# The last expert visit's results added in PSUM to the tokens' second rows, in a streaming encoder step

### Which function is being tuned?

```python
def hier_moe(h, ...):                       # top-1 of 4 groups, then top-2 of its 4 experts
    ...
    gates = jnp.sum(jax.nn.one_hot(e_id, N_EXPERTS, dtype=f32) * e_w[..., None], axis=1)
    hid = jax.nn.silu(jnp.einsum("td,edf->tef", t, w_gate)) * jnp.einsum("td,edf->tef", t, w_up)
    hid = hid * gates[..., None].astype(hid.dtype)
    out = jnp.einsum("tef,efd->td", hid, w_down)
...
    x = x + gate2 * hier_moe(h, ...)
...
return rmsnorm(x, final_norm_g), ...
```

### What does the change do?

The last visit is taken out of the loop on GpSimd and VectorE, and its results are not scattered. The DRAM rows are filled with zeros early in the kernel, so that a row that was never written reads as zero. SyncE loads the rows once the second last visit's scatter, the last visit's gate and up products and its last weight transfer are done; the tiles go to the slots of the gate and up weights, in six transfers with rows as stored in place of twelve. TensorE transposes the last visit's place matrix, and for each tile adds in PSUM the second rows (times the identity) and the last visit's results (times the transposed place matrix). VectorE adds the first rows to this, multiplies by gate 2 and adds the residual over all 2048 columns; GpSimd does none of it.

```diff
-        yrow = at(0, 6, D)
+        yrow = [at(o, D) for o in (EB, EB + D, EB + 2 * D, EB + 3 * D, 2 * SLOT, 2 * SLOT + D)]
+        PmT = at(3 * SLOT, TOK)
@@ SyncE
             sp.wait_ge(routed, 1)
-            ye_rows = ye_d.rearrange("(r h) (k n) -> r h k n", h=2, k=2)
             for j in range(3):
                 for c in range(2):
                     r = c * TOK + OFF[j]
-                    for h in range(2):
-                        sp.dma_start(yrow[0:NT[j], 2 * j + c, :].rearrange("q (k h n) -> q h k n", k=2, h=2)[:, h],
-                                     ye_rows[r:r + NT[j], h]).then_inc(x_in[j], 16)
+                    sp.dma_start(yrow[2 * j + c][0:NT[j]], ye_rows[r:r + NT[j], :]).then_inc(x_in[j], 16)
@@ GpSimd
-            pool.dma_start(conv_prompt[0, 0], csto[0:3, :]).then_inc(cs_stored, 16)
-            pool.dma_start(conv_sample[0, 0], csto[3:6, :]).then_inc(cs_stored, 16)
+            pool.dma_start(conv_prompt[0, 0], csto[0:3, :]).then_inc(side_stored, 16)
+            pool.dma_start(conv_sample[0, 0], csto[3:6, :]).then_inc(side_stored, 16)
+            pool.wait_ge(side_stored, 32)
+            step(pool.memset(csto, 0.0))
+            for k in range(5):
+                pool.dma_start(ye_rows[P * k:P * k + P, :], csto).then_inc(side_stored, 16)
...
+            with pool.Fori(0, last_visit) as i:
...
+                scatter(i)
+                pool.wait_ge(scattered, 16 * i + 16)
+                pool.sem_inc(Ye_free, 1)
+
+            pool.wait_ge(Xe_in, 16 * last_visit + 32)
+            pool.wait_ge(slot_used[A1], last_visit + 23)
+            pool.wait_ge(slot_in[W1], 16 * last_visit + 256)
             pool.sem_inc(routed, 1)
-            pool.wait_ge(tail_in, 48)
-            for j in range(3):
-                pool.wait_ge(x_in[j], 80)
-                add_rows(pool, step, j, slice(0, POOL_COLS)).then_inc(xf_pool, 1)
-            pool.wait_ge(cs_stored, 32)
@@ ScalarE
             def vnorm():
-                act.wait_ge(cs_stored, 32)
+                act.wait_ge(side_stored, 112)
...
+            act.wait_ge(turned, 8)
+            act.activation(PmT, PB[7][:, 0:TOK], ACT.Copy).then_inc(st_out, 1)
@@ TensorE
+            pe.wait_ge(Pm_ready, last_visit + 4)
+            for j in range(3):
+                last = tr(PB[7][:, OFF[j]:OFF[j] + NT[j]], Pm[0:NT[j], j, :], ident[0:NT[j], 0:NT[j]])
+            last.then_inc(turned, 1)
+            def sum_rows(few):
+                for j in range(3):
+                    n = NT[j]
+                    banks = (PB[0], PB[1], PB[6], PB[7]) if j != 1 else (PB[2], PB[3], PB[4], PB[5])
+                    pe.wait_ge(x_in[j], 48)
...
+                    for m in range(4):
+                        last = mm(banks[m][0:n, :], lhsT=ident[0:n, 0:n], rhs=yrow[2 * j + 1][0:n, N * m:N * m + N], start=True, stop=False)
...
+                    for m in range(4):
+                        h, k = m // 2, m % 2
+                        p = slice(64 * h, 64 * h + 64)
+                        if few:
+                            last = mm(banks[m][0:n, :], lhsT=PmT[p, OFF[j]:OFF[j] + n], rhs=Ye[p, N * k:N * k + N], start=False, stop=True)
+                        else:
+                            last = mm(banks[m][0:n, :], lhsT=PmT[:, OFF[j]:OFF[j] + n], rhs=Ye[:, N * m:N * m + N], start=False, stop=True)
+                        last.then_inc(rows_summed, 1)
@@ VectorE
+            with dve.Fori(0, last_visit) as i:
+                hidden(i)
+                pick(i + 3)
+                dve.wait_ge(Ye_free, i + 1)
+                V.tensor_copy(iout.bitcast(U32), itab[:, one(i)]).then_inc(iout_ready, 1)
+                results(i)
+            hidden(last_visit)
...             (the place matrix of the last visit, then its results)
             for j in range(3):
-                dve.wait_ge(x_in[j], 80)
-                add_rows(V, step, j, slice(POOL_COLS, D)).then_inc(xf_ready, 1)
+                r0 = yrow[2 * j][0:n]
+                dve.wait_ge(x_in[j], 48)
+                for m in range(4):
+                    dve.wait_ge(rows_summed, 4 * j + m + 1)
+                    last = V.tensor_tensor(r0[:, N * m:N * m + N], banks[m][0:n, :], r0[:, N * m:N * m + N], ALU.add)
+                    last.then_inc(rows_read, 1)
+                dve.wait_ge(rows_read, 4 * j + 4)
+                step(V.tensor_tensor(as_stored(r0), as_stored(r0), by_half(g2b[0:n, STREAM[j], :]), ALU.mult))
+                V.tensor_tensor(by_half(x1[0:n, j, :]), by_half(x1[0:n, j, :]), as_stored(r0), ALU.add).then_inc(xf_ready, 1)
                 if j:
                     finish(j - 1)
             finish(2)
```

More of the change, by code:

```diff
@@ L220, in trunk @@
         ye_d = nc.dram_tensor("expert_rows", (4 * TOK, D // 2), F32).ap()
+        ye_rows = ye_d.rearrange("(r h) n -> r (h n)", h=2)
         slot_in = [sem(f"slot{k}_in") for k in range(6)]
@@ L229, in trunk @@
         xT, hT_v, hT_s = map(sem, ("xT", "hT_v", "hT_s"))
-        rowsT, rows_out, gmT, gm_out_v, stTp, st_out = map(sem, ("rowsT", "rows_out", "gmT", "gm_out_v", "stTp", "st_out"))
+        turned, rows_out, gm_out_v, st_out = map(sem, ("turned", "rows_out", "gm_out_v", "st_out"))
         modrow_out, mod_stored, modT, mod_ready, h1_v, h1_s = map(
@@ L234, in trunk @@
         dtp, dt_read, adt_ready, cum, cum_out, spe = map(sem, ("dtp", "dt_read", "adt_ready", "cum", "cum_out", "spe"))
-        cs_t, cs_out, cs_stored = map(sem, ("cs_t", "cs_out", "cs_stored"))
+        cs_t, cs_out, side_stored = map(sem, ("cs_t", "cs_out", "side_stored"))
         sa_x, sa_s, xs_out, scm_out, xdt_ready = map(sem, ("sa_x", "sa_s", "xs_out", "scm_out", "xdt_ready"))
@@ L249, in trunk @@
         h2_stored = [sem(f"h2_stored{j}") for j in range(3)]
-        mod2_in, mod2T, wr_prod, wr_ready, x1Tp, x1T_out, lgp = map(sem, ("mod2_in", "mod2T", "wr_prod", "wr_ready", "x1Tp", "x1T_out", "lgp"))
-        gexp, gexp_in, mask_ready, rankp, tables, xf_ready, xf_pool = map(
-            sem, ("gexp", "gexp_in", "mask_ready", "rankp", "tables", "xf_ready", "xf_pool"))
+        mod2_in, wr_prod, wr_ready, x1Tp, x1T_out, lgp = map(sem, ("mod2_in", "wr_prod", "wr_ready", "x1Tp", "x1T_out", "lgp"))
+        gexp, gexp_in, mask_ready, rankp, tables, xf_ready, rows_summed = map(
+            sem, ("gexp", "gexp_in", "mask_ready", "rankp", "tables", "xf_ready", "rows_summed"))
         Pm_ready, info, idx_ready, Xe_in, XTp, XeT_v, XeT_s = map(
@@ L262, in trunk @@
         a_ready, dt_abs, Ye_free = map(sem, ("a_ready", "dt_abs", "Ye_free"))
+        rows_read = sem("rows_read")
         dve_step, pool_step, iota_int, slotno_ready = map(sem, ("dve_step", "pool_step", "iota_int", "slotno_ready"))
@@ L279, in trunk @@
         CH_BANK = (0, 1, 2, 3, 4, 5, 0, 1, 2, 3, 4, 5, 3, 4, 5, 6)
[L280 to L288, removed]
         def wc_cols(ch):
@@ L538, in scatter @@
                 with pool.Else():
-                    rows(ye_d.rearrange("(r h) n -> r (h n)", h=2), Ye, last_result)
+                    rows(ye_rows, Ye, last_result)
             pool.wait_ge(cleared, 2)
@@ L547, in _ @@
             pool.wait_ge(tables, 1)
-            passes = pool.value_load(nit[0:1, 0:1].bitcast(I32), min_val=1, max_val=PASSES)
+            last_visit = pool.value_load(nit[0:1, 1:2].bitcast(I32), min_val=NE - 1, max_val=PASSES * NE - 1)
             pool.wait_ge(idx_ready, 2)
@@ L551, in _ @@
             gather(1)
[L552 to L564, removed]
-            pool.sem_inc(routed, 1)
-            pool.wait_ge(tail_in, 48)
-            for j in range(3):
-                pool.wait_ge(x_in[j], 80)
-                add_rows(pool, step, j, slice(0, POOL_COLS)).then_inc(xf_pool, 1)
-            pool.wait_ge(cs_stored, 32)
+            with pool.Fori(0, last_visit) as i:
+                pool.wait_ge(idx_ready, i + 3)
+                pool.wait_ge(XTp, 4 * i + 8)
+                gather(i + 2)
+                pool.wait_ge(iout_ready, i + 1)
+                pool.wait_ge(Ye_v, 2 * i + 3)
+                pool.wait_ge(Ye_s, 2 * i + 3)
+                scatter(i)
[4 more added lines that the diff above has]
+            pool.wait_ge(slot_in[W1], 16 * last_visit + 256)
+            pool.sem_inc(routed, 1)
         @block.scalar
@@ L610, in _ @@
                 act.activation(hT[:, t, :], PB[t % 4][:, 0:TOK], ACT.Copy).then_inc(hT_s, 1)
-            act.wait_ge(stTp, 2)
+            act.wait_ge(turned, 5)
             for k in range(2):
@@ L807, in _ @@
                 act.wait_ge(xf_ready, j + 1)
-                act.wait_ge(xf_pool, j + 1)
-                act.activation(yrow[0:n, 2 * j + 1, :], x1[0:n, j, :], ACT.Square, accum_out=st[0:n, 80 + j:81 + j]).then_inc(fsq, 1)
+                act.activation(yrow[2 * j + 1][0:n], x1[0:n, j, :], ACT.Square, accum_out=st[0:n, 80 + j:81 + j]).then_inc(fsq, 1)
                 act.wait_ge(var, j + 3)
@@ L888, in _ @@
             tr(PB[4][:, P:P + 16], rows16[0:16, :], ident[0:16, 0:16])
```

(87 more changed lines are left out.)

### Where does the old version spend its time?

How to read it: one execution, slowest core, us unless ns; L and a number is a source line. 1 busy time by engine, 2 the same in 40 slices (tenths; PEclk the granted TensorE clock), 3 DMA queues, 4 the chain that set the end, 5 groups by cost and what they waited for, 6 DMA issues and landing times.

```text
span 1352.8 us, 14973 instructions
## 1 busy us (share of the span) xinstructions
PE 1167.4 (86%) x6039; PEld 627.6 (46%) x6040; DVE 300.7 (22%) x643; ACT 197.8 (15%) x389; POOL 98.0 (7%) x127
## 2 busy tenths in 40 slices
PE   2987989999999999999997299879978997899830
PEld 0544646545445445545554245544544454445410
DVE  1200312212222223211115411111111111111138
ACT  2210201112112213101101001110111011111102
POOL 2001000000000000100000000000000000000026
PEclk9998999999999999999997599999999999999975
DMA  9999477764765477483622568999999999999953
GB/s 314 389 388 355 164 308 318 300 261 187 275 253 219 188 302 296 172 315 125 249 99 88 183 250 325 395 410 415 395 425 410 375 390 424 407 389 402 424 182 96
DMA packets 84071, 401.12 MB, mean 297 GB/s; under 512 B 6537, under 2 KB 8825, under 8 KB 56093
## 3 DMA queue, kind: packets, MB, share of 16 engines
q1 hardware_dynamic: 75904, 371.21, 70.3%
q0 software_dynamic: 6896, 23.47, 5.0%
q10 hardware_dynamic: 1232, 5.88, 1.3%
HBM read 394.85 MB, written 17.22 MB: 305 GB/s over the span
## 4 chain that ended last, share of the span: by engine, by line
PE 69%; DMA 22%; DVE 5%; issue 1%; ACT 1%; SPq 1%; POOLq 0%; DVEq 0%; ACTq 0%
PE bank L830 21%; DMA arena<-in_w_gate_dram 12%; PE bank L1205 8%; PE bank L1202 6%; PE bank L927 6%; PE bank L834 5%; DMA arena<-in_w_ada_dram 5%; PE bank L825 4%; PE bank L1228 4%; DMA arena<-in_w_up_dram 4%; PE bank L866 3%; PE bank L1225 2%; PE bank L846 1%; PE bank L1188 1%; PE bank L1008 1%
## 5 line engine op out<-in xcount | busy, mean ns | idle before, releaser
L830 PE MATMUL bank<-arena 128*128 128x512 f32 x640 | 287.4, 600 | 0.0
L1202 PE MATMUL bank<-arena 128*64 128x256 f32 x1536 | 175.3, 386 | 30.6 <-DMA arena<-in_w_gate_dram 16.6
L830 PEld LDWEIGHTS bank<-arena 128*128 128x128 f32 x640 | 118.6, 191 | 136.6 <-issue 135.6
L1202 PEld LDWEIGHTS bank<-arena 128*64 128x64 f32 x1536 | 109.8, 138 | 100.0 <-DMA arena<-in_w_gate_dram 21.9
L1205 PE MATMUL bank<-arena 128*128 128x512 f32 x256 | 114.6, 609 | 14.9 <-DMA arena<-in_w_gate_dram 8.0
L1225 PE MATMUL bank<-arena 128*64 128x512 f32 x384 | 85.0, 595 | 6.0 <-DVE arena L1681 6.0
L927 PE MATMUL bank<-arena 128*128 128x320 f32 x320 | 88.5, 435 | 0.0
L1205 PEld LDWEIGHTS bank<-arena 128*128 128x128 f32 x256 | 49.6, 195 | 79.4 <-issue 68.7
L1678 DVE SCALAR_TENSOR_TENSOR arena<-bank,arena 128x512 f32<-128x512 f32 x16 | 12.0, 751 | 317.1 <-PE bank L1202 191.9
L927 PEld LDWEIGHTS bank<-arena 128*128 128x128 f32 x320 | 60.5, 190 | 30.3 <-issue 5.4
L834 PE MATMUL bank<-arena 128*64 128x256 f32 x640 | 73.5, 382 | 0.0
(11 more groups left out here) (325 smaller groups left out, 857.4 us busy)
## 6 DMA issues: line engine op xcount, KB each, us to landing
arena<-in_w_ada_dram SPq DMA_DIRECT2D x48, 2048.0 KB, 14.3
arena<-in_w_gate_dram SPq DMA_DIRECT2D x32, 2048.0 KB, 21.9
arena<-in_w_up_dram SPq DMA_DIRECT2D x32, 2048.0 KB, 22.3
arena<-in_w_down_dram SPq DMA_DIRECT2D x32, 2048.0 KB, 21.9
arena<-in_w_in_dram SPq DMA_DIRECT2D x16, 2048.0 KB, 8.0
arena<-in_w_out_dram SPq DMA_DIRECT2D x8, 2048.0 KB, 10.5
arena<-in_w_in_dram SPq DMA_DIRECT2D x4, 1536.0 KB, 18.7
arena<-mod_final POOLq DMA_DIRECT2D x6, 1024.0 KB, 18.7
```

The costliest lines, as they stand in the source:

```text
L830: return mm(bank[:, :], lhsT=xT_[:, t, OFF[j]:OFF[j] + P], rhs=w, start=start, stop=stop)
L1202: last = mm(PB[bank][64 * h:64 * h + 64, 0:HALF], lhsT=XeT[:, t0 + t, 0:64], rhs=slots_w[slot][:, t, HALF * h:HALF * h + HALF], start=star ...
```

### What were the times without the change?

| what | value |
|---|---|
| time, median of 3 runs | 1353.19 us (1351.77 to 1354.58) |
| the profiled execution's own time | 1354.46 us |
| span of that execution | 1352.8 us |
| PE busy | 1167.4 us (86%) |
| DVE busy | 300.7 us (22%) |
| POOL busy | 98.0 us (7%) |
| HBM read, written | 394.85 MB, 17.22 MB |
| chain that ended last | PE 69%, DMA 22%, DVE 5% |

### What was predicted before the run?

One serial chain after the last down product sets the end. Row sums some 11 us earlier and VectorE's work 32 us against 34 gain 13 us; 1 us is given back: 1341 us, range 1335 to 1348.

### Faster or slower?

Change in run time: -0.62%.

| | before | after |
|---|---|---|
| time, median of 6 runs each | 1353.57 us (1349.87 to 1355.74) | 1344.95 us (1341.97 to 1347.86) |
| ratio after / before | | 0.9938, 95% interval 0.9918 to 0.9957 |
| span of the profiled execution | 1352.8 us | 1343.5 us |
| POOL busy, DVE busy | 98.0 us, 300.7 us | 73.7 us, 296.1 us |
| HBM written | 17.22 MB | 21.94 MB |

The kernel became faster by 0.62%, which is 8.4 us of 1353.6, with an interval of 5.8 to 11.1 us.

What follows compares the result with a forecast made beforehand.

Steps and rivals of the forecast that it cites:

- The start of the row sums: At the kernel's end, VectorE was to start its row sums near 1303 us instead of 1313.8, some 11 us earlier.
- When the loads can start: Row loads start behind the last down transfer, put near 1289 us; the first tile's rows are there near 1298.
- TensorE's share: Before VectorE's first sum: 3 us for the first PSUM bank, with 128x512 products at 0.6 us each.
- VectorE's chain: Row sums and normalisations at the end, without GpSimd: 7.7 us a tile against 8.9, in all 32 us against 34.
- The zero fill: Early 5.2 MB store, mostly in DMA slack; 1 us given back for it together with first-used branches.
- The case for a loss: Fill holds up weight transfers by 13 us, TensorE's half-speed sums add 5 us: about 1359 us; chance of slower 0.04.

### Why was the prediction right, and which of its terms were off?

The kernel became faster by 8.4 us (ratio 0.9938, interval 0.9918 to 0.9957; 1344.95 us), inside the forecast range of 1335 to 1348 us, and less than the 12 us that were named as likeliest.

**The main cause is two gains, of similar size as far as the times can tell.** The first is VectorE, freed from GpSimd beside it: with all columns on VectorE and nothing else changed, the old kernel took 0.9959 of its time, 5.6 us less. The second is the row loads that run under the last down product: holding them until that product was done, with all else of the change in place, brought the kernel from 0.9938 back to 0.9970, 4.3 us with an uncertainty of some 3 us. In the traces it lengthened the time from the last down product to the first row sum from 8.2 to 14.4 us. The two add up to 9.9 us, which agrees with the 8.4 measured within these uncertainties. The place product by itself gains nothing that the runs show. It takes the scatter off the path, but its sums on TensorE come onto it, and the time from the last product to the first row sum was 14.4 us with the loads held (2 us of it from TensorE's clock, which had fallen in the wait), 15.0 us with the scatter still there and only VectorE's columns changed. The times of these two kernels do not differ beyond their intervals either (0.9970 and 0.9959). What it does is let the loads go early, since no load has to wait for the last visit's scatter any more.

**The start of the row sums** was forecast 11 us earlier and came 7.8 us earlier against the last down product (8.2 us behind it instead of 16.0). Two terms of that step were mis-sized.

- *When the loads can start.* I took 1278.5 us as the landing of the last up weights, and so the last down transfer near 1289. The row was the first half's: a visit's up weights come in two transfers. The old kernel's own trace has the second half's issue at 1256.7 us and its landing 26.7 us later, at 1283.4, and the last down transfer's at 1267.2 and 26.0 us later, at 1293.2:

```profile
L395 SPq DMA_DIRECT2D arena<-in_w_up_dram x1: 332/332/332, 1256.7 to 1256.7; - x1
DMA to landing us min/median/max: 26.7/26.7/26.7
...
L395 SPq DMA_DIRECT2D arena<-in_w_down_dram x1: 384/384/384, 1267.2 to 1267.2; - x1
DMA to landing us min/median/max: 26.0/26.0/26.0
```

  The chain does not show the second half, because TensorE did not wait for it: in this execution the first half's products ran long enough, at a granted clock of 0.52 from 1278.5 to 1282.0 us. In the changed kernel's timeline it waited for both halves, which landed at 1281.6 and 1286.6 us, and the last down transfer landed at 1296.4, only 4.3 us before the last product's end (4.5 in the old kernel). The loads took 7.0 us from there (9 were forecast), so the rows came 3.2 us after that end instead of about with it, and 1.8 us after ScalarE had the place matrix ready.
- *TensorE's share.* From the first product to VectorE's first sum 3 us were forecast and 4.9 passed: the four identity products took 3.7 us, not 4 times 0.6, since each is two matmul records (x8 in the timeline), and the first bank is complete only behind all four.

**VectorE's chain** was forecast 2 us shorter and became 4.3 us shorter (30.0 us against 34.3). The mechanism was right. A product of 2048 columns took 2.29 us, as 2.35 had been forecast, where 1280 columns beside GpSimd took 2.98; the bank sums were 0.62 to 0.66 us each in the place of 0.75. The Trainium skill, "SBUF — State Buffer", section "Who interferes with whom", states that a VectorE instruction with two SBUF inputs contends with a GpSimd instruction that reads SBUF. The trace agrees: in the old kernel VectorE's instructions of 1280 columns took some 3 us where one of GpSimd's was already running, and the excess was gone in the run where GpSimd did none. The 1.49 us of the first were read as VectorE alone, but GpSimd's instruction began only 0.04 us behind it:

```profile
1313.77 1.49 DVE L286 TENSOR_TENSOR arena<-arena 128x1280 f32<-128x1280 f32 x1 [14.71 <-DMA arena<-expert_rows]
1313.81 3.10 POOL L286 TENSOR_TENSOR arena<-arena 128x768 f32<-128x768 f32 x1 [12.31 <-DMA arena<-expert_rows]
1315.29 2.97 DVE L287 TENSOR_TENSOR arena<-arena 128x1280 f32<-128x1280 f32 x1
1316.99 2.93 POOL L287 TENSOR_TENSOR arena<-arena 128x768 f32<-128x768 f32 x1
```

VectorE's and GpSimd's instructions end in turn (1315.3, 1316.9, 1318.3, 1319.9 us), about 1.5 us apart, as if each waited for the other's to finish. So sharing these columns saved no time.

**How the errors add up.** The start of the row sums gained some 3 us less than forecast and VectorE's chain some 2 us more. The two have opposite signs and largely cancel, so that the total came so close is in part luck. The forecast put 11 of 13 us on the earlier start, where the two gains measured are of similar size.

**The zero fill** was forecast to be nearly free, and is: alone in the old kernel it took 1.0006 (0.9993 to 1.0020) of the time. The slack is not wide. Done twice it cost 6.9 us, and TensorE waited 3.1 us for weights, until 346.6 us. The forecast's 1 us was for the fill and for branches used for the first time; no run here shows the latter.

**The case for a loss** needed the fill to hold weights up and TensorE's clock to be at half in the sums. Neither came: the granted clock was 1.00 from 1300.7 to 1321 us. It is not an empty danger, though. With the loads held, TensorE was idle for 7 us, the clock in its first sums was 0.71, and they took 2 us more.

**What is not settled.** In the pair of traces the time from the last product to the first row sum and VectorE's chain together are 12.1 us shorter, more than the 8.4 measured. One part is the old kernel's profile: its time from product to first row sum was 16.0 us, while three other traces with the same scatter and loads show 14.8 to 15.0; with those the end is 11.0 us shorter. The fill may take 0.8. The other 1.8 us lie inside the interval. In the profile of the changed kernel the last down product ended 2.9 us later than in the old one; but the first large product after the convolution's state rows, in the same place in all kernels and ahead of the fill, started anywhere from 290.2 to 296.7 us in the seven traces taken, so such an amount says nothing in a single trace.

### What carries over to other kernels?

Before moving a load ahead, find the transfer that it will stand behind and read that one's landing, not the first wait of its kind: a wait in the chain can be for the first half of a pair. When a second engine shares element-wise work with VectorE on data in SBUF, time one instruction with and without it; here the share of GpSimd made VectorE's part slower by more than it took off, and giving all of it to VectorE gained 5.6 us for an edit of a few lines. A store of zeros can be free in idle DMA time, but that time is a budget, and it is read in a table by stretch, not from the mean of the page.

### What did the runs show of the hardware that was not expected?

Issuing the row loads earlier did not bring all of them earlier. The strip of DMA of the changed kernel from 1286 to 1316 us (40 slices of 0.75 us) shows the last down transfers landing while the DMA share falls for some 8 us, to nothing at 1295.8, and the row loads filling DMA only behind them:

```profile
DMA  9986554442321009599898989999899899910000
```

In the run where the loads did not wait for the last down transfer, they were issued 6 us earlier against the last up product and filled that gap. But then a slope came at the end of the rows: 3 tenths for about 4 us, with TensorE waiting 4.5 us for the second tile. That is one execution, the slowest of that kernel's ten. The share is a mean over 16 DMA engines, so a low one can mean a few engines that are still busy or all of them busy now and then; which it is, these traces do not show.
